# Hybrid attention and retention layer on 8 cores: the first row loads issued from ScalarE's queue

**Profile.** How to read it: one execution, slowest core, us unless ns; L and a number is a source line. 1 busy time by engine, 2 the same in 40 slices (tenths; PEclk the granted TensorE clock), 3 DMA queues, 4 the chain that set the end, 5 groups by cost and what they waited for, 6 DMA issues and landing times.

```text
span 310.2 us, 4451 instructions; the slowest of 8 cores (307.1 to 310.2 us)
## 1 busy us (share of the span) xinstructions
PE 296.6 (96%) x1471; PEld 247.1 (80%) x1471; DVE 141.1 (45%) x337; ACT 124.2 (40%) x282; POOL 12.2 (4%) x25
## 2 busy tenths in 40 slices
PE   7889798999999999999999999999999999999990
PEld 6669686888888888888888888888888888889880
DVE  2666858837116446263554526344051400234452
ACT  4655779753027526426162514515053100430030
POOL 0000000000001000000000000000000000001100
PEclk9999999999999999999999999999999999999998
DMA  6999877785403533451616132130412510031012
GB/s 136 273 320 307 248 221 214 231 261 176 136 3 115 156 135 93 112 167 38 169 42 199 22 113 85 52 135 2 136 26 112 160 43 2 0 93 42 2 53 84
DMA packets 12118, 38.14 MB, mean 123 GB/s; under 512 B 1600, under 2 KB 2752, under 8 KB 12096
## 3 DMA queue, kind: packets, MB, share of 16 engines
q1 hardware_dynamic: 12096, 37.86, 40.1%
HBM read 36.81 MB, written 1.05 MB: 122 GB/s over the span
## 4 chain that ended last, share of the span: by engine, by line
PE 81%; DMA 10%; SPq 2%; ACT 2%; issue 2%; DVE 2%; DVEq 0%; POOLq 0%; ACTq 0%
PE proj L461 62%; PE proj L642 7%; DMA stage<-w_blocks 7%; PE ps_state L535 4%; DMA stage<-x_turned 3%; PE proj L585 2%; SPq L401 2%; PE ps_pair L553 1%; PE ps_pair L557 1%; PE ps_pair L621 1%; PE ps_pair L624 1%; PE ps_turn L599 1%; PE ps_turn L572 1%; PE ps_turn L513 1%; PE ps_pair L610 1%
## 5 line engine op out<-in xcount | busy, mean ns | idle before, releaser
L461 PE MATMUL proj<-w_sb,x_sb 128*128 128x512 f32 (+1 forms) x960 | 221.4, 388 | 2.0 <-DVE w_sb L898 1.9
L461 PEld LDWEIGHTS proj<-w_sb,x_sb 128*128 128x128 f32 x960 | 174.8, 188 | 38.0 <-issue 3.2
L889 DVE SCALAR_TENSOR_TENSOR x_sb<-stage,gain,x_sb 128x128 fp32r<-128x128 f32 x112 | 31.6, 347 | 25.7 <-ACT x_sb L706 25.2
L776 ACT ACTIVATE kv_sb<-proj,rs 128x512 f32<-128x512 f32 x14 | 9.7, 691 | 79.9 <-PE proj L461 79.9
L706 ACT ACTIVATE x_sb<-stage,gain 128x128 fp32r<-128x128 f32 x112 | 34.4, 393 | 0.1
L898 DVE TENSOR_TENSOR w_sb<-stage,w_sb 128x1024 fp32r<-128x1024 f32 x18 | 21.6, 1223 | 11.8 <-ACT w_sb L722 11.7
L722 ACT CAST w_sb<-stage 128x1024 fp32r<-128x1024 f32 x18 | 18.3, 1053 | 4.8 <-DMA stage<-w_blocks 4.8
L977 DVE TENSOR_TENSOR kv_sb<-proj,kwr 128x512 f32<-128x512 f32 x14 | 9.7, 691 | 20.8 <-PE proj L461 20.4
L439 POOL TENSOR_TENSOR rs<-zs,minus_half 128x1 f32<-128x1 f32 x16 | 8.8, 549 | 232.8 <-DVE zs L918 232.8
L795 ACT ACTIVATE score<-score,ntop 128x129 f32<-128x129 f32 x16 | 6.3, 395 | 28.2 <-DVE ntop L999 28.2
L535 PEld LDWEIGHTS ps_state<-kv_sb 128*128 128x128 f32 x112 | 14.6, 191 | 1.1
(11 more groups left out here) (111 smaller groups left out, 205.9 us busy)
## 6 DMA issues: line engine op xcount, KB each, us to landing
stage<-w_blocks SPq DMA_DIRECT2D x19, 512.0 KB, 5.5
stage<-x_rows SPq DMA_DIRECT2D x17, 512.0 KB, 5.5
stage<-x_turned SPq DMA_DIRECT2D x14, 512.0 KB, 4.8
stage<-w_out_att SPq DMA_DIRECT2D x4, 512.0 KB, 6.1
stage<-w_out_ret SPq DMA_DIRECT2D x4, 512.0 KB, 5.5
stage<-x_turned SPq DMA_DIRECT2D x8, 128.0 KB, 6.9
gates<-w_blocks SPq DMA_DIRECT2D x2, 512.0 KB, 13.4
out<-gates SPq DMA_DIRECT2D x4, 256.0 KB, 2.5
```

Of the source, the lines that this page charges most:

```text
L461: mm = nc.tensor.matmul(bank[:, 0:width], x_sb[:, xn, xp, k, :], w_sb[:, home, wp, k, 0:width], start=(first and k == ks[0] and xp + wp == 0),
L776: nc.scalar.activation(v_sb[:, ci % 2, :], proj[1][:, :], ACT.Copy, scale=rs[:, ci + 2:ci + 3]).then_inc(v_kept, 1)
L889: last = nc.vector.scalar_tensor_tensor(out=x_sb[:, x_home(n), 1, k, :], in0=raw[:, P * k:P * (k + 1)], scalar=gain[:, k:k + 1], in1=x_sb[ ...
```

**Timings so far.**

| what | value |
|---|---|
| median time | 310.74 us (3 runs, 310.63 to 311.05) |
| the profiled execution: its own span, slowest core | 310.2 us |
| spans of the 8 cores | 307.1 to 310.2 us |
| PE busy | 296.6 us (96%) |
| PEld busy | 247.1 us (80%) |
| DVE busy | 141.1 us (45%) |
| ACT busy | 124.2 us (40%) |
| DMA in the chain that ended last | 10% |
| HBM read | 36.81 MB |

**Task.**

```python
h = rms_norm(x, g_pre)                       # x: 1 x 2048 x 1024, float32
proj = jnp.einsum('bsd,dc->bsc', h, w_in)    # 1024 -> 3328 columns
rq, rk, rv, rg, aq, ak, av, ag = jnp.split(proj, bounds, axis=-1)
ret = retention(rq, rk, rv) * jax.nn.silu(rg)                # 4 heads, chunks of 128
att = swa_sink_attention(aq, ak, av, sinks) * jax.nn.silu(ag)  # window 128, 8 heads on 2
out = jnp.einsum('bsc,cd->bsd', jnp.concatenate([ret, att], axis=-1), w_out)
return x + rms_norm(out, g_post)
```

**Modification.** The loads of `g_pre` and of the first four row pieces are taken from SyncE's list and issued by ScalarE, as its first work. After them ScalarE waits for a memset of VectorE and copies one column of zeros to a new tile, `first_act`, which is read by nothing; this is its first activation instruction, and the table load stands ahead of it. `source` and `load_early` are moved out of SyncE's block, and `load_early` takes the queue as an argument.

```diff
+FIRST_ROWS = [i for i, (at, _) in enumerate(EARLY_LOADS) if at[0] == "x"][:4]
...
+        first_act = sb("first_act", [P, 1])
...
+        def load_early(queue, i):
+            piece, part = EARLY_LOADS[i]
+            if piece == "ident":
+                queue.dma_start(ident, consts[:, C_IDENT:C_IDENT + P]).then_inc(ident_in, 16)
+                return
+            cols = slice(0, DM) if part is None else tile_cols(piece, part)
+            queue.dma_start(early_home[piece][:, cols], source(piece)[:, cols]).then_inc(early_in[i], 16)
...
-            for i in range(2):
-                load_early(i)
-            sp.dma_start(gain[:, :], g_pre).then_inc(gain_in, 16)
-            for i in range(2, len(EARLY_LOADS)):
-                load_early(i)
+            for i in range(len(EARLY_LOADS)):
+                if i not in FIRST_ROWS:
+                    load_early(sp, i)
...
+            act.dma_start(gain[:, :], g_pre).then_inc(gain_in, 16)
+            for i in FIRST_ROWS:
+                load_early(act, i)
+
+            act.wait_ge(zeros_made, 1)
+            nc.scalar.copy(first_act[:, :], v_sb[:, 0, 0:1])
             for i in range(len(FIRST_STEPS)):
```

More of the change, by code:

```diff
@@ L377, in layer, with source @@
         OUT_PIECES = [(t, slice(SEC * c, SEC * (c + 1))) for t, c in OUT_UNITS]
+        def source(piece):
+            kind, *at = piece
+            if kind == "x":
+                return x_turned[ROW_ORDER[at[0]], :, :]
+            if kind == "n":
+                return x_rows[ROW_ORDER[at[0]], :, :]
+            if kind in ("att", "ret"):
+                return (w_out_att if kind == "att" else w_out_ret)[at[0], :, :]
+            if BLOCKS[at[0]] == "akav":
+                return w_akav[at[1], :, :]
+            return w_blocks[[i for i in BLOCKS if i != "akav"].index(BLOCKS[at[0]]), at[1], :, :]
+        def load_early(queue, i):
[5 more added lines that the diff above has]
+            queue.dma_start(early_home[piece][:, cols], source(piece)[:, cols]).then_inc(early_in[i], 16)
         block = ctx.enter_context(nc.Block())
@@ L382, in _ @@
         def _(sp):
[L383 to L401, removed]
             def load(n):
```

**Effect.** The kernel needs nearly the same time, 0.26% less.

| what | before | after |
|---|---|---|
| median time | 310.89 us (10 runs, 310.47 to 311.91) | 310.18 us (10 runs, 309.64 to 310.58) |
| ratio of the times | | 0.9974, 95% interval 0.9963 to 0.9985 |
| profiled execution, slowest core | 310.2 us (core 3) | 308.5 us (core 6) |
| spans of the 8 cores, profiled execution | 307.1 to 310.2 us | 305.7 to 308.5 us |

The kernel is faster by 0.71 us, 0.26%. The two profiled executions lie 1.7 us apart and overstate that. In every execution of the changed kernel the time stands 1.75 to 1.84 us above the span of the slowest core, so the profile of before, at 310.2 us, is one of an execution near 312.0 us, while the median one was near 309.1 us.

A forecast was written before the change was run, and what follows sets the result against it. The prediction took loads to bound the kernel where the change acts. Half of the remaining 1.4 us of idle DMA time was expected as gain: 310.74 - 0.7 = 310.0 us, with a range of 308.7 to 311.1 us.

The forecast's parts named there:

- the term for the idle time: First 10 us, DMA share 0.75 at 191 GB/s: at 269 GB/s the 1.91 MB need 7.1 us, at most about 2.9 us gained.
- Loads bound the start, and their shift reaches the end: Waits run over load transfers, then TensorE is nearly gapless: a shift of the loads should reach the end almost whole.
- ScalarE's earlier start is worth nothing: ScalarE starts about 0.4 us earlier, but later idled 1.90 us for the second weight piece: by itself no gain at the end.
- The first row step would be earlier too: On ScalarE: gains are there early, removing the 0.19 us wait before the first row step; first cast at 4.9, not 5.13.
- The gain comes from idle DMA engines in the first 10 us, half of 1.4 us: Of at most 2.9 us, about 1.5 us is program start and first latency; half the remaining 1.4 us expected, 0.7 us.
- the five issues that leave SyncE: Start of SyncE's queue: five issues of 0.42 to 0.43 us each move to ScalarE, later issues come about 2.2 us earlier.

**Why the prediction was right, and where it was thin.**

The prediction was 310.0 us, 0.7 us below the time before; measured were 310.18 us and a fall of 0.71 us (310.89 to 310.18 us). That the size fits so closely is in part luck, as the term for the idle time below shows.

**The main cause.** The kernel is faster because its weight loads leave SyncE earlier and more bytes land in the first 20 us: 5.0 MB on the mean of the 8 cores against 4.6 MB before. At the 320 GB/s of the following 10 us the 0.4 MB are some 1.3 us of loading (an estimate from these two numbers). The later loads stand on that, TensorE's gapless work starts earlier (at 48.7 against 50.8 us on the mean of the 8 cores in the two profiles, of which the one before was of a long execution), and 1.0 us of it is seen in the mean span on one chip, 0.85 us in the slowest core. SyncE issues the second, third and fourth piece of its weight loads at 1.5, 2.0 and 2.4 us instead of 2.4, 3.4 and 4.8 us. Without these earlier issues a second queue brought nothing: with the queue of ScalarE kept and five loads of 4 KB put in SyncE's old places, 4.4 MB had moved and the kernel took 313.26 against 312.35 us; with SyncE held back by waits and nothing added, 4.5 MB had moved and TensorE's gapless work started at 50.2 us, as in the kernels without the gain (50.0 to 50.9 us, against 48.6 to 48.9 us with it). That last kernel was faster all the same, 311.33 against 312.66 us and 0.8 us in the mean span, but these 0.8 us lie behind VectorE's last operation, at the end of the span. Neither run restores the old issue times exactly: in both, the fourth weight load leaves later than it did before, by 1.1 and 0.6 us on the mean of the cores. That the earlier issues alone would do, without a second queue, is not shown.

The Trainium skill, "DMA: Bandwidth & Descriptors", section "Issuing engines are not separate DMA queues", says that loads from several engines run on the same 16 DMA engines and that concurrent issue saves only the sequencer's time. The traces agree: the second queue without earlier issues on SyncE brought no bytes (4.4 and 4.5 MB against 4.6 MB by 20 us), and the engines' busy share barely moved with the change (0.70 to 0.72 up to 10 us, on the mean of the cores).

**Loads bound the start, and their shift reaches the end.** Right. The chain still runs over transfers up to 45 us, and from the start of gapless work to the end it is 258.0 against 258.4 us on the slowest cores of the two profiles.

**ScalarE's earlier start is worth nothing.** Right, as far as it can be measured. The first cast was forecast for 4.9 instead of 5.13 us and came at 4.88 us on the slowest core (5.28 instead of 5.68 us on the mean of the 8). With the early table load alone, all loads on SyncE, it came at 3.77 us, yet the cast of the second piece of weights stood at 9.72 us (9.66 us before), and the kernel took 311.92 against 312.35 us, ratio 0.9993 (0.9971 to 1.0015). With the loads on ScalarE's queue but without the early table load the ratio was 0.9967 (0.9943 to 0.999).

**The first row step would be earlier too.** Wrong, though no effect on the end is seen. The prediction counted the wait for the gains that goes, 0.19 us, and not the wait for the row that comes. The row now stands beside 1 MB of weights that SyncE has issued by 2.4 us, and the first row step moved from 5.95 to 6.36 us, with a wait of 0.86 us for its load (6.28 to 6.70 us on the mean of the 8 cores).

**The gain comes from idle DMA engines in the first 10 us, half of 1.4 us.** The size came out right, the account only half. Of 2.9 us the prediction took off 1.5 us for the start of the program. In both profiles no byte moves before 2.0 us, so 0.9 us was left and not 1.4, and no row stood behind the half. In the first 10 us 2.00 MB moved instead of 1.75 MB, 0.8 us at 300 GB/s, which is nearly all of the 0.9 us, but the busy share rose by 0.02 only. Most of the gain is a higher rate of engines that counted as busy: in the kernel before, packets of 4 KB that began between 5 and 6 us on the profiled core took 1.0 to 2.8 us, where one usually takes 0.16 us, and their engines counted as busy. In the kernel before, traffic fell to between 0 and 82 GB/s from 5.6 to 7.2 us on the profiled core; in the changed kernel the lowest slices were 97 to 159 GB/s. Another 0.16 MB came from 10 to 20 us, which the prediction had left out.

**It did not say which part would fill them.** The prediction named the five issues that leave SyncE, 2.2 us of its time, and also idle DMA engines that get filled, and did not say whether the earlier issues or the second queue would fill them. The runs point to the earlier issues. They do not price them: on one queue, with the first four row loads made two, SyncE was spared two issues and the kernel took 312.35 against 312.66 us, ratio 0.9997 (0.998 to 1.0014), which is no gain that can be measured; it also put more row bytes ahead of the first weights. Why traffic pauses near 6 us on half of the cores, and whether two queues ride over such a pause better once both hold work, stays open.

**What to carry to other kernels.**

In a start that loads bound, count the bytes landed by a fixed point on all cores rather than the DMA busy share, and look at what stands ahead of the large loads on their queue: each small load cost about 0.43 us of issue time here. The second issuing engine helped here only where the first one's issues really came earlier, and bringing the table load forward gained nothing measurable while the engine waited for data anyway. Compare kernels on the same chip and in many executions before explaining a difference of two single profiles, and when a test kernel turns out faster, look at where in the span before crediting the theory.

**What the runs showed of the hardware that was not expected.**

- The wait for the last stores was shorter where an instruction fetch fell earlier. With three more waits in SyncE's stream and other work added at the start, the fetch packet moved from 1.6 to 1.9 us before the end to 5.9 to 6.1 us before it, and the part from VectorE's last addition to the end became 0.8 us shorter (3.28 to 2.45 us). A second profiled execution of that kernel has it too (2.4 to 2.8 us). The coincidence is shown; that the fetch is the cause is argued, not tested.
- Issuing is not of constant length. A load over 128 partitions took 0.33 to 0.46 us to issue where it was among the first few, from either engine; with more loads issued ahead of it, one took SyncE 1.37 us.
- The kernel before had a mean span of 307.81 us on one chip and of 308.88 and 308.89 us on two others, more than the whole effect of the change.
